# Sums of squares of an eight-core decoder layer: the four chunks are added by GpSimd or VectorE before the ones matmul

**Trace summary.** One profiled execution on the slowest core, in us unless ns is written; L12 is line 12 of the kernel. 1 busy time (PEld: TensorE's weight loads), 2 busy tenths in 40 slices (PEclk: granted clock), 3 DMA queues, 4 the chain that ended last, 5 costly groups with the idle time before them and its releaser, 6 DMA issues.

```text
span 1698.6 us, 32486 instructions; the slowest of 8 cores (1676.1 to 1698.6 us)
## 1 busy us (share of the span) xinstructions
PE 1592.0 (94%) x12064; PEld 1112.8 (66%) x12064; DVE 677.5 (40%) x1374; ACT 534.3 (31%) x1046; POOL 71.7 (4%) x142
## 2 busy tenths in 40 slices
PE   4899999999889997888999999999999999999994
PEld 1446565566788886777866666666666666666563
DVE  2213421227561536665204235522553245324267
ACT  3123321111583465666461221122112211221120
POOL 2000000201101000000000000000000000000000
PEclk9899999999999999999999999999999999999997
DMA  9955496997969428837283425252525243434346
GB/s 217 190 174 154 140 163 161 193 199 140 232 126 192 119 91 214 163 116 170 75 155 63 94 57 100 51 100 50 100 50 100 57 94 62 89 64 87 94 143 163
DMA packets 79801, 212.36 MB, mean 125 GB/s; under 512 B 6688, under 2 KB 46496, under 8 KB 75168
## 3 DMA queue, kind: packets, MB, share of 16 engines
q0 software_dynamic: 18064, 112.18, 37.3%
q1 hardware_dynamic: 57552, 83.39, 17.4%
q10 hardware_dynamic: 4032, 14.71, 2.2%
HBM read 281.10 MB, written 39.22 MB: 189 GB/s over the span
## 4 chain that ended last, share of the span: by engine, by line
PE 83%; DVE 7%; DMA 6%; issue 2%; ACT 2%; DVEq 0%; ACTq 0%; SPq 0%; POOL 0%; POOLq 0%
PE bank L1199 25%; PE bank L1216 21%; PE bank L760 7%; PE bank L747 6%; PE bank L989 5%; PE bank L1230 4%; PE bank L860 3%; PE bank L844 3%; PE bank L732 2%; DMA xr<-x_scr 2%; DMA w<-w_ff_l 2%; DMA wall<-w_in_l 2%; PE bank L1070 2%; DVE Y L1947 1%; PE bank L948 1%
## 5 line engine op out<-in xcount | busy, mean ns | idle before, releaser
L1199 PE MATMUL bank<-mixed,w 128*128 128x384 bf16 (+2 forms) x3264 | 455.3, 301 | 7.7 <-DMA w<-w_ff_l 7.2
L1199 PEld LDWEIGHTS bank<-mixed,w 128*128 128x128 bf16 x3264 | 319.4, 98 | 138.2 <-issue 8.2
L1216 PE MATMUL bank<-hid,w 128*128 128x384 bf16 (+1 forms) x2496 | 364.7, 309 | 0.0
L1216 PEld LDWEIGHTS bank<-hid,w 128*128 128x128 bf16 x2496 | 243.3, 97 | 119.3
L2068 DVE TENSOR_TENSOR YA<-YA,bank 128x384 f32<-128x384 f32 (+1 forms) x288 | 138.4, 509 | 418.5 <-PE bank L1216 409.4
L1663 ACT ACTIVATE rl<-bank 128x384 f32<-128x384 f32 (+2 forms) x204 | 89.4, 438 | 576.2 <-PE bank L1199 576.2
L2068 DVE TENSOR_TENSOR YB<-YB,bank 128x384 f32<-128x384 f32 (+1 forms) x288 | 138.5, 509 | 29.2 <-PE bank L1216 19.8
L747 PE MATMUL bank<-hT,wall 128*128 128x384 bf16 (+2 forms) x832 | 130.4, 317 | 14.9 <-DVE hT L1726 9.7
L989 PE MATMUL bank<-mixed,wo 128*128 128x256 bf16 (+1 forms) x1024 | 122.1, 277 | 1.3 <-DVE mixed L1918 1.3
L747 PEld LDWEIGHTS bank<-hT,wall 128*128 128x128 bf16 x832 | 82.5, 100 | 60.9 <-issue 26.5
L760 PE MATMUL bank<-wall,hT 128*128 128x512 bf16 x544 | 120.4, 383 | 0.0
(11 more groups left out here) (163 smaller groups left out, 1201.9 us busy)
## 6 DMA issues: line engine op xcount, KB each, us to landing
w<-w_ff_l POOLq DMA_DIRECT2D x29, 2048.0 KB, 14.4
wall<-w_in_l POOLq DMA_DIRECT2D x32, 512.0 KB, 21.1
x_scr<-Y ACTq DMA_DIRECT2D x24, 512.0 KB, 6.4
wo<-w_out_l POOLq DMA_DIRECT2D x16, 512.0 KB, 18.1
x<-xp SPq DMA_DIRECT2D x8, 768.0 KB, 10.2
x<-xm SPq DMA_DIRECT2D x8, 768.0 KB, 10.4
xr<-x_scr SPq DMA_DIRECT2D x12, 512.0 KB, 5.9
w<-w_ff_l POOLq DMA_DIRECT2D x12, 512.0 KB, 21.1
```

The source lines that it names most:

```text
L1199: m = pe.matmul(out=bk[:, 0:hi - lo], lhsT=w[:, ft, c, :], rhs=self.mixed[:, c, lo:hi], start=(c == 0), stop=(c == 15))
L1216: m = pe.matmul(out=bk[:, 0:hi - lo], lhsT=self.w2[k % 4][:, cc, dc * 128:(dc + 1) * 128], rhs=self.hid[j % 3][:, cc, lo:hi], start=(cc == ...
```

**Starting point.**

| what | value |
|---|---|
| median of 3 runs | 1694.65 us (1690.8 to 1698.92) |
| the profiled execution, its own time | 1699.66 us |
| its span on the slowest core | 1698.6 us |
| TensorE matmul busy | 1592.0 us (94%) x12064 |
| VectorE busy | 677.5 us (40%) |
| ScalarE busy | 534.3 us (31%) |
| GpSimd busy | 71.7 us (4%) x142 |
| stretches of the span | projection to 301 us, queries and pool 301 to 436, attention to 518, rows 518 to 816, MLP to 1580, last products and norm to the end |
| TensorE busy in 540 to 700 us, clock | 148.94 of 160 us, 0.96 |
| TensorE busy in 700 to 760 us, clock | 50.52 of 60 us, 0.91 |

**Computes.**

```python
def rmsnorm(x, g):
    return x * rsqrt(mean(x * x, axis=-1) + EPS) * g
...
h = rmsnorm(x, g_mix_pre); proj = h @ w_in            # pool | q | k | v
mixed = concat(pool_mix(u), dilated_attention(q, k, v))
x = x + rmsnorm(mixed @ w_out, g_mix_post)            # sums s1
h = rmsnorm(x, g_mem_pre)                             # sums s2
x = x + rmsnorm(memory_attention(h), g_mem_post)      # sums s3
h = rmsnorm(x, g_ffn_pre)                             # sums s4
x = x + rmsnorm(square(relu(h @ w_ff1)) @ w_ff2, g_ffn_post)   # sums f
```

**Modification.** In the rows stage and the last norm GpSimd adds chunks 0 and 1 to chunks 2 and 3 in place, in bf16, and then the two results, also in bf16, so the sum takes one matmul a quarter instead of four. In the projection VectorE does the same for groups 2 to 6, with an f32 intermediate that lies where the key rotation keeps its temporaries. The places of the sum matmuls in TensorE's order stay. The first query units go over the token groups in the order 1, 2, 0. Some load gates move: in the prologue, for the first MLP weights, and for the memory caches.

```diff
--- before.py
+++ after.py
@@ -316,6 +316,7 @@
         self.kst = [sb("kst%d" % i, [128, 384], F32, o + 1536 * i) for i in range(6)]
         self.kstb = [sb("kstb%d" % i, [128, 384], BF16, o + 768 * i) for i in range(12)]; o += 9216
         self.rt = [sb("rt%d" % i, [128, 384], F32, o + 1536 * i) for i in range(4)]
+        self.rt2 = sb("rt2", [128, 2, 384], F32, o)
         self.qst = [sb("qst%d" % i, [128, NT], BF16, o + 2080 * i) for i in range(3)]; o += 6240
 
         assert o <= M + 16448
@@ -418,7 +419,7 @@
             add(("K", 6, i), "A")
         for t in range(2):
             add(("V", 6, 0, t), "A")
-        for gi in range(3):
+        for gi in (1, 2, 0):
             add(("Q", 0, gi), "D")
             add(("Q", 1, gi), "D")
         for i in range(2, 8):
@@ -661,6 +662,8 @@
 
         self.evA = mk("unit_left_act"); self.evD = mk("unit_left_dve")
 
+        self.sqh = mk("squares_halved"); self.sqs = mk("squares_added")
+        self.sqh_p = mk("row_squares_halved"); self.sqs_p = mk("row_squares_added")
         self.sqd = mk("squared"); self.ln = mk("log_of_mean"); self.rsd = mk("root"); self.hq = mk("rows_scaled")
 
         self.cast = mk("cast"); self.rot = mk("rotated"); self.h15 = mk("last15_kept"); self.wst = mk("window_step"); self.win = mk("windows")
@@ -727,6 +730,10 @@
         k = self.stats[key]
         if q == 0 and k >= 2:
             pe.wait_ge(*self.ln(k - 2))
+        if key[0] != "a" or key[1] >= 2:
+            pe.wait_ge(*(self.sqs if key[0] == "a" else self.sqs_p)(key, q))
+            pe.matmul(out=self.bank[k % 2][:, 0:n], lhsT=self.cb("ones"), rhs=sq[:, 0, 0:n], start=(q == 0), stop=(q == 3)).then_inc(self.stq.up(key, q), 1)
+            return
         pe.wait_ge(*self.sqd(key, q))
         for c in range(4):
             i = pe.matmul(out=self.bank[k % 2][:, 0:n], lhsT=self.cb("ones"), rhs=sq[:, c, 0:n], start=(q == 0 and c == 0), stop=(q == 3 and c == 3))
@@ -854,14 +861,14 @@
         pe = self.nc.tensor
         n = GROUPS[gi][1] - GROUPS[gi][0]
         bk = self.pe_room(("Q", i, gi))
-        if gi == 0:
+        if gi == (1 if i < 2 else 0):
             pe.wait_ge(*self.d_w[i]("q"))
         for c in range(16):
             m = pe.matmul(out=bk[:, 0:n], lhsT=self.ws[i][:, c * 128:(c + 1) * 128], rhs=self.hdst(3 + gi)[:, c, :], start=(c == 0), stop=(c == 15))
         m.then_inc(self.mm.up("Q", i, gi), 1)
 
     def pe_queries(self):
-        for gi in range(3):
+        for gi in (1, 2, 0):
             self.pe_q_unit(0, gi)
             self.pe_q_unit(1, gi)
         for i in range(2, 8):
@@ -1267,6 +1274,14 @@
         elif g:
             act.wait_ge(*self.stq(("a", g - 1), q + 2))
         act.activation(out=self.sq[q % 2][:, :, 0:n], in_=self.rows(self.x[slot], n), func=AF.Square).then_inc(self.sqd.up(("a", g), q), 1)
+
+    def add_squares(self, eng, key, q, sq, n):
+
+        eng.wait_ge(*(self.sqs(key, q - 1) if q else self.rot(("k", key[1] - 1), "b")))
+        eng.wait_ge(*self.sqd(key, q))
+        eng.tensor_tensor(out=self.rt2[:, :, 0:n], in0=sq[:, 0:2, 0:n], in1=sq[:, 2:4, 0:n], op=ALU.add).then_inc(self.sqh.up(key, q), 1)
+        eng.wait_ge(*self.sqh(key, q))
+        eng.tensor_tensor(out=sq[:, 0, 0:n], in0=self.rt2[:, 0, 0:n], in1=self.rt2[:, 1, 0:n], op=ALU.add).then_inc(self.sqs.up(key, q), 1)
 
     def act_proj_root(self, g):
         if g >= 2:
@@ -1773,6 +1788,9 @@
             self.k_free(dve, k0 + 1)
             self.dve_rotate(("k", g), self.cst[g % 2], [self.bk(("K", g, 0)), self.bk(("K", g, 1))], [("K", g, 0), ("K", g, 1)], self.rt,
                             [self.k_stage(g, k0)[:, 0:n], self.k_stage(g, k0 + 1)[:, 0:n]], n, (("k", g - 1), "b") if g else None)
+            if g >= 1:
+                for q in range(4):
+                    self.add_squares(dve, ("a", g + 1), q, self.sq[q % 2], GA[g + 1][2])
             for q in range(4):
                 self.dve_scaled(g + 1, q)
         for v in self.v_units((3, 4, 5)):
@@ -2104,7 +2122,7 @@
         g.wait_ge(*self.d_x[1](0, 1))
         for i in range(3):
             self.load_chunk(i, self.w_in_l[16 + i], "k")
-        g.wait_ge(*self.d_x[5](1, 1))
+        g.wait_ge(*self.d_x[4](1, 0))
         for i in range(3, 8):
             self.load_chunk(i, self.w_in_l[16 + i], "k")
         for i in range(8):
@@ -2186,36 +2204,59 @@
 
     def pool_rows(self):
         g = self.nc.gpsimd
-        for ft in range(4):
-            g.wait_ge(*self.mm("WO", 3, 4 + ft))
-            self.load_ahead(0, ft)
-        g.wait_ge(*self.mm("WO", 3, 13))
+        for n, (kind, gg, q) in enumerate(self.squares):
+            self.pool_squares((kind, gg), q, self.sq2[n % 2], GP[gg][1] - GP[gg][0])
+            if (kind, gg, q) == ("s4", 0, 1):
+                g.wait_ge(*self.mm("WO", 3, 7))
+                for ft in range(4):
+                    self.load_ahead(0, ft)
+            if (kind, gg, q) == ("s4", 0, 3):
+                g.wait_ge(*self.mm("WO", 3, 9))
+                for ft in range(3):
+                    self.load_ahead(1, ft)
+            if (kind, gg, q) == ("s1", 3, 3):
+                g.wait_ge(*self.mm("WO", 3, 15))
+                self.load_ahead(1, 3)
+                self.load_mem_caches()
+            if (kind, gg, q) == ("s4", 2, 2):
+                g.wait_ge(*self.mm("SM", 1))
+                for ft in range(4):
+                    self.load_ahead(2, ft)
+            if (kind, gg, q) == ("s3", 3, 3):
+                g.wait_ge(*self.mm("XO", 3, 15))
+                self.load_ff(3, *self.ff[3])
+
+    def pool_squares(self, key, q, sq, n):
+
+        g = self.nc.gpsimd
+        g.wait_ge(*self.sqd(key, q))
+        g.tensor_tensor(out=sq[:, 0:2, 0:n], in0=sq[:, 0:2, 0:n], in1=sq[:, 2:4, 0:n], op=ALU.add).then_inc(self.sqh_p.up(key, q), 1)
+        g.wait_ge(*self.sqh_p(key, q))
+        g.tensor_tensor(out=sq[:, 0, 0:n], in0=sq[:, 0, 0:n], in1=sq[:, 1, 0:n], op=ALU.add).then_inc(self.sqs_p.up(key, q), 1)
+
+    def load_mem_caches(self):
+        g = self.nc.gpsimd
         g.dma_start(out=self.Kcm[:, :, :, :].rearrange("p s h k -> p (s h k)"), in_=self.cmem_k).then_inc(self.d_km.up(), 16)
         g.dma_start(out=self.Vcm[:, :, :, :].rearrange("p s k c -> p (s k c)"), in_=self.cmem_v).then_inc(self.d_vm.up(), 16)
-        for ft in range(3):
-            self.load_ahead(1, ft)
-        g.wait_ge(*self.mm("WO", 3, 15))
-        self.load_ahead(1, 3)
-        g.wait_ge(*self.mm("SM", 1))
-        for ft in range(4):
-            self.load_ahead(2, ft)
+
+    def load_ff(self, k, kind, j):
+        g = self.nc.gpsimd
+        if kind == "f1":
+            g.dma_start(out=self.w1[k % 4][:, :, :, :].rearrange("p a c j -> p (a c j)"), in_=self.w_ff1_l[j]).then_inc(self.d_wf[k % 4].up("f1", j), 16)
+        else:
+            g.dma_start(out=self.w2[k % 4][:, :, :].rearrange("p c d -> p (c d)"), in_=self.w_ff2_l[j]).then_inc(self.d_wf[k % 4].up("f2", j), 16)
 
     def pool_ffn(self):
         g = self.nc.gpsimd
         for k, (kind, j) in enumerate(self.ff):
-            if k < AHEAD:
+            if k < 4:
                 continue
-            if k == 3:
-                g.wait_ge(*self.mm("XO", 3, 15))
-            elif k >= 4:
-                pk, pj = self.ff[k - 4]
-                g.wait_ge(*(self.mm("F1", pj, 3 if pj < AHEAD else 2, 3) if pk == "f1" else self.mm("F2", pj, 15, 2)))
-            if kind == "f1":
-                g.dma_start(out=self.w1[k % 4][:, :, :, :].rearrange("p a c j -> p (a c j)"), in_=self.w_ff1_l[j]).then_inc(self.d_wf[k % 4].up("f1", j), 16)
-            else:
-                g.dma_start(out=self.w2[k % 4][:, :, :].rearrange("p c d -> p (c d)"), in_=self.w_ff2_l[j]).then_inc(self.d_wf[k % 4].up("f2", j), 16)
-
-
+            pk, pj = self.ff[k - 4]
+            g.wait_ge(*(self.mm("F1", pj, 3 if pj < AHEAD else 2, 3) if pk == "f1" else self.mm("F2", pj, 15, 2)))
+            self.load_ff(k, kind, j)
+        for gi, (lo, hi) in enumerate(GROUPS):
+            for q in range(4):
+                self.pool_squares(("f", gi), q, self.sqf[q % 2], hi - lo)
 
     def program_sp(self):
         self.sp_proj()
@@ -2271,7 +2312,7 @@
             self.sp_x(0, q)
         self.sp_cs(0)
 
-        sp.wait_ge(*self.d_w[1]("k"))
+        sp.wait_ge(*self.d_w[0]("k"))
         for q in range(4):
             self.sp_x(1, q)
         self.sp_cs(1)
```

**Predicted.** The kernel was taken to be bound by TensorE, busy for 94% of the span. Gains of about 40 us less some 28 us of new costs gave about 12 us: 1682 us, range 1652 to 1707 us.

**Outcome.** Run time went up by 4.9%.

| | before | after |
|---|---|---|
| median | 1696.48 us (4 runs) | 1779.79 us (4 runs) |
| ratio to the kernel before | 1 | 1.0487 (95% interval 1.0446 to 1.0528) |
| span of the profiled execution, slowest core | 1698.6 us | 1777.5 us |

The change makes the kernel slower by 4.9%, about 83 us.

What follows compares the result with a forecast made beforehand.

Steps and rivals of the forecast that it cites:

- the worst way: Rows: GpSimd takes over 2 us a quarter, nearly every sum waits and TensorE's clock drops; about 1712 us.
- 20 to 35 us in all: Rows: sums waiting for GpSimd's additions, about a third to a half of 64 quarters, return 20 to 35 us.
- some 28: Whole kernel: all new costs together, in rows, projection and last norm, set against 40 us of gains.
- about three times: Last norm: pays the latency of the additions about three times, once at the very end, some 4 us.
- The 21 us for 192 matmuls: Rows: 192 of 256 sum matmuls leave, at 0.11 us each, a gain of about 21 us.
- as forecast: Last norm: 36 sum matmuls leave, a gain of about 5 us.
- its 8 us: Projection: 60 sum matmuls leave at 0.11 to 0.163 us, a gain of about 8 us.
- four of 1 us each: Projection: the first quarter of four key stages stands behind the rotation on VectorE, about 1 us each.
- The 3.7 us at the query rotation: Query units: they stop waiting 3.7 us for VectorE's rotation, which already ran in the new order.
- absorbed by waits for weights and rows: Rows: part of the 20 to 35 us of new waits is absorbed by waits for weights and rows.

Runs made afterwards that it cites:

- kernel with both uses put back: Changed kernel with GpSimd's additions taken out of rows and last norm and four sum matmuls back; the rest of the change stays: 1685 us, ratio 0.9933.

**Why the prediction was wrong.**

The forecast was 1682 us, a gain of some 12 us against the kernel before, with 1652 to 1707 us as its range. The kernel takes 1779.8 us, beyond the range and beyond the 1712 us that was named as the worst way.

**The main cause.** GpSimd's two additions were put between ScalarE's square and a sum matmul whose place in TensorE's fixed order did not move. TensorE waited 74.9 us for them in the rows (41 of 64 quarters) and 32.8 us in the last norm (12 of 12). With the additions taken out of both stages and four matmuls back the kernel took 1685 us, 95 us less. With the same additions made after sums of four matmuls, where no matmul waits for them, it took 1707.7 us. With four matmuls back in the rows alone it took 1710 us, and with the last norm's sums then moved two units later in the order, and nothing else changed, 1684.4 us: the last stage went from 146.8 to 121.9 us.

**The wait was named, its size was not right.** This is the step that turned a gain into a loss. The prediction said that the additions stand in a path with a slack of 0.3 us at the quarter it looked at, and that a sum would then wait. It put the additions at 1 to 2 us, a third to a half of the 64 rows quarters as tight, and 1 to 1.5 us for each, 20 to 35 us in all. Its own factors reach further: 21 to 32 quarters at 1 to 1.5 us are 21 to 48 us. Its sum then used "some 28" for everything that comes, which leaves 20 us for the rows beside 4 us in the projection and 4 us in the last norm, the lower end. The additions came out at the top of their range, the number of waits and the length of one were put too low. Rows of the changed kernel (duration in ns: min/median/max):

```profile
L2233 POOL TENSOR_TENSOR sqp<-sqp x64: 1149/1167/6523, 527.3 to 860.2; 128x512 bf16<-128x512 bf16 x48, 128x520 bf16<-128x520 bf16 x16
L2235 POOL TENSOR_TENSOR sqp<-sqp x64: 611/612/1475, 528.6 to 861.5; 128x256 bf16<-128x256 bf16 x48, 128x260 bf16<-128x260 bf16 x16
```

1.17 plus 0.61 us is 1.8 us before the handovers, and the means are 1.35 and 0.64 us; 41 quarters wait, 64%, 1.8 us each: 75 us where 20 to 35 stood. GpSimd's copies of 0.3 to 0.4 us, from which the additions were estimated, have one input and 15 to 240 elements to a partition; the first addition here has 512. The slope here is (1149 - 611) / 256 = 2.1 ns for each element of a partition. The Trainium skill, GPSIMD Engine Reference, section Elementwise — side-by-side cycle accounting, gives about 2.6 cycles for each element of a two-input addition, there in fp32; at the 1.2 GHz of its Specifications that would be 2.2 ns, an estimate from that page, and the trace agrees with 2.1 ns, here in bf16.

**In proportion the last norm was the worst miss.** Its price was put at the latency "about three times", some 4 us. The additions made that stage 34.5 us longer than one matmul a quarter without them does (149.8 against 115.3 us), and 26 us were lost against leaving it alone. There the sums stand every fourth unit, with two units of 1.96 us between the last product of a quarter and its sum, 3.9 us. The readout by VectorE (0.55 us), the square (1.48 us) and additions of 1.64 and 0.91 us with their handovers exceed that in every quarter. Only three waits showed before, and they did not tell how little was left in the other nine.

**The slowing between GpSimd and VectorE was not foreseen.** In the rows the same 294 VectorE instructions took 181 us, not 143. With the additions made after the sums, where TensorE does not wait for them, this and ScalarE's wait to reuse the squares' tile made the kernel 23 us longer than without additions, 20.9 us of it in the rows; it is a second cost, not the main one. It also lengthened the additions themselves: the first one by 86.4 - 64 x 1.149 = 13 us in all, which can be part of the 74.9 us.

**The clock was named only for the worst case.** The prediction counted a lower clock only if nearly every sum of the rows waited. With 41 of 64 waiting, TensorE was already busy 14.5 us longer in the rows for the same matmuls than in a kernel with one matmul and no addition (260.7 against 246.3 us). After the longest wait, 7.22 us, the granted clock was 0.50 and twelve matmuls took 2.76 us, where they had taken 1.47. How much of the 14.5 us is the clock, and how much is the end of the matmul before each stop, was not taken apart.

**The gains.** The 21 us for 192 matmuls of the rows were an upper bound taken as a gain. A kernel with one matmul a quarter and no addition, which sums only the first of every four chunks, had rows 8.1 us shorter than with four matmuls: TensorE's busy time there fell by 15.8 us (262.0 to 246.3), and its waits for VectorE and ScalarE grew by 6 us. The last stage became 5.1 us shorter, as forecast. On the other side a gain was missed: with GpSimd's additions taken out and four matmuls back the slowest core's rows took 279.8 us, against 298.0 us before the change. As the kernel before varies from core to core, the medians of the eight cores say more: 280 against 288 us. On the slowest cores VectorE's waits for reloaded rows fell from 19.5 to 7.5 us, TensorE's for squares from 16.1 to 3.4 us, and its 7.2 us wait for the first MLP weights went, while a new one of 9.4 us for VectorE came. The only edits left in that stage are the load gates, and the loads of the caches for memory attention now stand behind the last of the second MLP weight tile. Which gate gave what was not tried apart. The projection showed little of its 8 us: the cores reached the rows at 510 to 525 us before and at 512 to 519 us after. There were 6.2 us of waits for VectorE's additions at the sums, four of them, where the forecast had four of 1 us each, and waits for scaled rows went from 9.7 to 14.2 us. The 3.7 us at the query rotation were won. Everything but GpSimd's additions and their thinner sums is worth 11 us (ratio 0.9933).

**The check that was missed.** The forecast let part of the new waits be absorbed by waits for weights and rows. Such waits amounted to 23.3 us in the rows of the kernel before (16.1 and 7.2 us), but the new waits came on top, 74.9 us in 41 quarters where squares had been waited for in 9; only the 7.2 us wait went.

**What to carry to other kernels.**

To move work from a busy engine to an idle one, count each handover on the busy engine's fixed order: list every place where it reads the result, subtract the new latency from the slack at that place, and sum the negative ones; what the saved matmuls gave by themselves (at most 18 us here) is small beside that (75 and 33 us). Move the reader in the order with the work: with the last norm's sums two units later, 24.9 of the 26.4 us that this stage had lost were back. A second engine's work beside VectorE is not free even off the path, and where two kernels seem to differ only in the work removed, price the removed work by a kernel that removes it without paying.

**What the runs showed of the hardware.**

GpSimd and VectorE hold each other up when both read from SBUF, the memory that holds the tiles, and VectorE reads two operands there. Two VectorE lines with the additions out of the way (kernel with both uses put back: busy us, mean ns, then idle):

```profile
L1981 DVE SCALAR_TENSOR_TENSOR mixed<-Y,cft,rsp 128x256 bf16<-128x256 f32 (+1 forms) x128 | 51.4, 477 | 40.1 <-ACT rsp L1264 40.1
...
L1965 DVE SCALAR_TENSOR_TENSOR Y<-Y,cft,xr 128x256 f32<-128x256 f32 (+1 forms) x80 | 33.5, 480 | 10.5 <-DMA xr<-x_scr 7.5 <-DVE Y L1955 3.0
```

and in the changed kernel:

```profile
L1981 DVE SCALAR_TENSOR_TENSOR mixed<-Y,cft,rsp 128x256 bf16<-128x256 f32 (+1 forms) x128 | 66.3, 591 | 53.6 <-ACT rsp L1264 53.6
...
L1965 DVE SCALAR_TENSOR_TENSOR Y<-Y,cft,xr 128x256 f32<-128x256 f32 (+1 forms) x80 | 43.2, 601 | 4.7 <-DVE Y L1955 3.3 <-DMA xr<-x_scr 1.4
```

477 ns became 591, 480 became 601. It goes both ways, as two places of the changed kernel's timeline show.

```profile
687.40 3.85 DVE L1965 SCALAR_TENSOR_TENSOR Y<-Y,cft,xr 128x256 f32<-128x256 f32 x4 [0.17 <-DVE Y L1955]
687.54 1.37 POOL L2233 TENSOR_TENSOR sqp<-sqp 128x520 bf16<-128x520 bf16 x1 [3.61 <-ACT sqp L1489]
...
694.89 16.28 DVE L1981 SCALAR_TENSOR_TENSOR mixed<-Y,cft,rsp 128x256 bf16<-128x256 f32 x32
...
705.66 6.52 POOL L2233 TENSOR_TENSOR sqp<-sqp 128x512 bf16<-128x512 bf16 x1 [3.48 <-ACT sqp L1489]
```

Four VectorE instructions that take 1.67 us alone took 3.85 us while GpSimd ran from 687.54 us on; and one GpSimd addition that takes 1.15 us alone took 6.52 us beside an unbroken series of VectorE's. It ended at 712.18 us, 1.0 us after that series. Three other first additions beside the same series, which started at 694.56, 696.43 and 700.26 us, took 1.15 to 1.33 us, so not every one is held up; what decides it was not tried. The slow one gave TensorE its longest wait, 7.2 us. VectorE's additions from a PSUM bank were not touched: 0.55 us each on the timeline of the last stage, also beside an addition of GpSimd (1647.62 us). The Trainium skill, SBUF — State Buffer, section Who interferes with whom, says that a VectorE instruction with two SBUF inputs contends with a GpSimd instruction that reads SBUF, and one with at most one SBUF input does not. The trace agrees: 477 to 591 ns for the first kind, 0.55 us with and without for the second.
